# Low halves of every second prefix tile on GpSimd, rounded own decays, a rearranged last RMS, and new orders of work on all engines

### What does this kernel compute?

```python
    log_a = (jax.nn.log_sigmoid(gate_logit) / GLA_GATE_NORMALIZER)   # (B,L,H,dk)
    ...
    cum = jnp.cumsum(la, axis=2)                 # within a chunk of 64
    total = cum[:, :, -1]
    kdec = kc * jnp.exp(total[:, :, None] - cum)
    U = jnp.einsum('bncht,bnchv->bnhtv', kdec, vc)
    G = jnp.exp(total)
    def step(S, inp):
        g, u = inp
        S = g[..., None] * S + u
        return S, S
    ...
    h = h + (jax.nn.silu(hn2 @ w_gate[l]) * (hn2 @ w_up[l])) @ w_down[l]
    return rms_norm(h[:, META_PAD + N_META:], final_norm_w)
```

### What does the change do?

GpSimd makes the remainder x minus its rounded part for prefix tiles 2, 4, 6, 8, 10 and 12, under a semaphore of its own, `x_lo_pool`; VectorE keeps the others. The own log decays are split into high and low parts, and the triangle and chunk columns move from the float32 constants to the rounded ones, so that `own_decays` is made of single-pass products on parts. In the last RMSNorm the 1/D goes into ScalarE's square, the mean is built in one cell, tile 1's second half is scaled and weighted in one operation (without a weighting ahead), ScalarE scales the first half of both tiles, and the last store of a first half is issued from ScalarE's queue. The order of the streams of all engines is new in many places: load order on SyncE, and the order of projections, transposes, logits, prefix sums and value and gate products on TensorE.

```diff
+        def low_on_pool(i):
+            return i % 2 == 0 and 2 <= i < PRE
+        def x_lo_made(i):
+            return (x_lo_pool, i // 2) if low_on_pool(i) else (x_lo_ready, sum(not low_on_pool(j) for j in range(i + 1)))
+        def pool_x_lo(pool, i):
+            pool.wait_ge(x_hi_ready, i + 1)
+            nc.gpsimd.tensor_tensor(x_slot(x_lo, i), x_in[:, (EDGE + 1 + i) % 2, :], x_slot(x_hi, i).bitcast(F32),
+                                    ALU.subtract).then_inc(x_lo_pool, 1)
...
         def own_decays(pe):
-            pe.wait_ge(la_ready, 1)
+            pe.wait_ge(own_lo, 1)
             pe.wait_ge(gq_out, 1)
-            nc.tensor.matmul(bank[:, B_DECAY, :], tri, gb[:], start=True, stop=True)
+            pe.wait_ge(carry_set, 1)
+            for i, la in enumerate((la_hi, la_lo)):
+                nc.tensor.matmul(bank[:, B_DECAY, :], tri, la[:], start=i == 0, stop=i == 1)
             for t in range(OWN):
                 for p in range(2):
                     c = t * 4 + p * 2
-                    ins = nc.tensor.matmul(bank[:, B_LOGIT, c:c + 2], gb[:, t * GK + p * P:t * GK + (p + 1) * P],
-                                           cst[:, C_CHUNK:C_CHUNK + 2], start=True, stop=True)
+                    for i, la in enumerate((la_hi, la_lo)):
+                        ins = nc.tensor.matmul(bank[:, B_LOGIT, c:c + 2], la[:, t * GK + p * P:t * GK + (p + 1) * P],
+                                               carry[:, S_CHUNK:S_CHUNK + 2], start=i == 0, stop=i == 1)
             ins.then_inc(own_decay, 1)
+        def own_split_hi(act):
+            act.wait_ge(la_ready, 1)
+            nc.scalar.activation(la_hi[:], gb[:], ACT.Copy).then_inc(own_hi, 1)
+        def own_split_lo(dve):
+            dve.wait_ge(own_hi, 1)
+            nc.vector.tensor_tensor(la_lo[:], gb[:], la_hi[:].bitcast(F32), ALU.subtract).then_inc(own_lo, 1)
...
-            nc.scalar.activation(junk[:, 0:HALF], x_own[:, t, half * HALF:(half + 1) * HALF], ACT.Square,
+            nc.scalar.activation(junk[:, 0:HALF], x_own[:, t, half * HALF:(half + 1) * HALF], ACT.Square, scale=D ** -0.5,
...
+        def scale_weighted(dve):
+            c = slice(HALF, D)
...
+            nc.vector.tensor_scalar(x_own[:, 0, c], hs[:, 0, c], rs2[:, 1, 0:1], None, ALU.mult).then_inc(fin_ready, 1)
+        def scale_and_store(act, t):
+            c = slice(0, HALF)
...
+            nc.scalar.activation(x_own[:, t, c], hs[:, t, c], ACT.Copy, scale=rs2[:, 1, t:t + 1]).then_inc(act_scaled, 1)
+            if t == OWN - 1:
+                act.wait_ge(act_scaled, OWN)
+                act.dma_start(out[t][:, c], x_own[:, t, c]).then_inc(stored, 16)
+        def scale_and_weight(dve):
+            c = slice(HALF, D)
+            dve.wait_ge(rs2_ready, 2 * OWN)
+            nc.vector.scalar_tensor_tensor(out=x_own[:, 1, c], in0=x_own[:, 1, c], scalar=rs2[:, 1, 1:2], in1=fwb[:, c],
+                                           op0=ALU.mult, op1=ALU.mult).then_inc(fin_ready, 1)
...
 SyncE
                 load_x(sp, 2)
-                sp.dma_start(carry_sb, setup[:, 0:2 * P]).then_inc(carry_in, 16)
                 load_xt(sp, 4)
-                load_xt(sp, 3)
                 load_x(sp, 3)
-                units(N_GG + 1)
                 load_x(sp, 4)
+                units(N_GG + 2)
+                sp.dma_start(carry_sb, setup[:, 0:S_ROW]).then_inc(carry_in, 16)
...
 TensorE
-                key_proj(pe, 10, 0)
                 decay_sums(pe, 2)
-                key_proj(pe, 10, 1)
-                keys_of(11)
+                key_proj(pe, 11, 0)
                 rank_transpose(pe, 4)
+                key_proj(pe, 11, 1)
                 prefix_sum(pe, 4, (1,))
+                logits(pe, 4)
                 prefix_sum(pe, 4, (0,))
-                logits(pe, 4)
...
 VectorE, the end
-                for half in range(2):
-                    final_add(dve, 1, half)
-                final_scale(dve, 0, 0)
-                for half in range(2):
-                    final_weight(dve, 1, half)
-                    h_mean(dve, 1, 1, half)
-                final_scale(dve, 1, 0)
+                final_add(dve, 1, 0)
+                final_add(dve, 1, 1)
+                h_mean(dve, 1, 1, 0)
+                final_weight(dve, 1, 0)
+                h_mean(dve, 1, 1, 1)
+                scale_weighted(dve)
+                scale_and_weight(dve)
```

More of the change, by code:

```diff
@@ L115, in build @@
         cst = alloc("cst", [P, CONSTS])
-        ident, tri = cst[:, C_ID:C_ID + P], cst[:, C_TRI:C_TRI + P]
-        carry = alloc("carry", [P, 2 * P], F32R)
-        later, ones = (carry[:, i:i + P] for i in (S_LATER, S_ONES))
+        ident = cst[:, C_ID:C_ID + P]
+        carry = alloc("carry", [P, S_ROW], F32R)
+        later, ones, tri = (carry[:, i:i + P] for i in (S_LATER, S_ONES, S_TRI))
         n1 = alloc("n1", [P, KT])
@@ L257, in build @@
         down_done, fin_added, stored = sem("down_done"), sem("fin_added"), sem("stored")
-        fin_weighted, fin_ready = sem("fin_weighted"), [sem(f"fin_ready{half}") for half in range(2)]
+        fin_weighted, fin_ready, act_scaled = sem("fin_weighted"), sem("fin_ready"), sem("act_scaled")
         def last_use(g, i):
@@ L406, in load_x @@
             if last > EDGE:
-                sp.wait_ge(x_lo_ready, last - EDGE)
+                sp.wait_ge(*x_lo_made(last - EDGE - 1))
             sp.dma_start(x_in[:, m % 2, :], x[EDGE if m == TILES else m]).then_inc(x_loaded[m % 2], 16)
@@ L1292, in final_weight @@
             nc.vector.tensor_tensor(hs[:, t, c], x_own[:, t, c], fwb[:, c], ALU.mult).then_inc(fin_weighted, 1)
[L1294 to L1304, removed]
+        def scale_weighted(dve):
+            c = slice(HALF, D)
+            dve.wait_ge(fin_weighted, 2)
+            dve.wait_ge(rs2_ready, OWN + 1)
+            nc.vector.tensor_scalar(x_own[:, 0, c], hs[:, 0, c], rs2[:, 1, 0:1], None, ALU.mult).then_inc(fin_ready, 1)
+        def scale_and_store(act, t):
+            c = slice(0, HALF)
+            act.wait_ge(fin_weighted, 2 * t + 1)
+            act.wait_ge(rs2_ready, OWN + t + 1)
+            act.wait_ge(ss2_ready, 2 * OWN + 2 * t + 2)
+            nc.scalar.activation(x_own[:, t, c], hs[:, t, c], ACT.Copy, scale=rs2[:, 1, t:t + 1]).then_inc(act_scaled, 1)
[7 more added lines that the diff above has]
+                                           op0=ALU.mult, op1=ALU.mult).then_inc(fin_ready, 1)
         N_KG, N_GG, N_GV, N_OUT, N_FFN = (UNIT_OF[u] for u in (("kg", 0), ("gg", 0), ("gv", 0), ("out", 0), (("G", 0), 0)))
@@ L1353, in _ @@
                 load_xt(sp, 8)
+                units(N_GG + 1)
                 load_xt(sp, 9)
+                sp.dma_start(gwb[:], gw).then_inc(gw_in, 16)
                 units(N_GG)
@@ L1371, in _ @@
                         sp.dma_start(fwb, fw).then_inc(fw_in, 16)
+                sp.wait_ge(act_scaled, 1)
+                sp.dma_start(out[0][:, 0:HALF], x_own[:, 0, 0:HALF]).then_inc(stored, 16)
                 for t in range(OWN):
-                    for half in range(2):
-                        c = slice(half * HALF, (half + 1) * HALF)
-                        sp.wait_ge(fin_ready[half], t + 1)
-                        sp.dma_start(out[t][:, c], x_own[:, t, c]).then_inc(stored, 16)
+                    sp.wait_ge(fin_ready, t + 1)
+                    sp.dma_start(out[t][:, HALF:D], x_own[:, t, HALF:D]).then_inc(stored, 16)
                 sp.wait_ge(stored, 16 * 2 * OWN)
@@ L1401, in _ @@
                 key_proj(pe, EDGE, 0)
+                rank_transpose(pe, 0)
                 scores(pe, 0)
-                rank_transpose(pe, 0)
+                key_proj(pe, 3, 0)
+                logits(pe, 0)
                 key_proj(pe, EDGE, 1)
-                keys_of(3)
+                prob_transposes(pe, 0)
+                key_proj(pe, 3, 1)
                 scores(pe, 1)
-                logits(pe, 0)
-                prob_transposes(pe, 0)
                 keys_of(4)
@@ L1414, in _ @@
                 rank_transpose(pe, 1)
-                keys_of(5)
+                key_proj(pe, 5, 0)
+                logits(pe, 1)
                 weighted_values(pe, 1)
-                logits(pe, 1)
                 scores(pe, 3)
                 prob_transposes(pe, 2)
+                key_proj(pe, 5, 1)
                 keys_of(6)
+                decay_sums(pe, 0)
                 weighted_values(pe, 2)
-                decay_sums(pe, 0)
                 rank_transpose(pe, 2)
@@ L1517, in _ @@
                 prefix_sum(pe, PRE - 1)
+                gv(1, 0)
+                gv(2, 0)
+                gv(3, 0)
+                edge_sum(pe)
                 gv(0, 1)
+                sum_transposes(pe)
                 gv(1, 1)
[L1520 to L1523, removed]
                 gv(2, 1)
+                gv(3, 1)
                 mix_transposes(pe, 0)
-                gv(3, 1)
                 mix_transposes(pe, 1)
@@ L1658, in _ @@
                 exps(act, 2)
-                split_xt_hi(act, 7)
```

(163 more changed lines are left out.)

161 lines of the change are left out of this document (72 added, 89 removed).

### What does the profiler show before the change?

How to read it: one execution, slowest core, us unless ns; L and a number is a source line. 1 busy time by engine, 2 the same in 40 slices (tenths; PEclk the granted TensorE clock), 3 DMA queues, 4 the chain that set the end, 5 groups by cost and what they waited for, 6 DMA issues and landing times.

```text
span 403.9 us, 5878 instructions; the slowest of 8 cores (402.4 to 403.9 us)
## 1 busy us (share of the span) xinstructions
PE 390.9 (97%) x2225; PEld 330.3 (82%) x2225; DVE 259.4 (64%) x394; ACT 221.4 (55%) x351; POOL 24.6 (6%) x48
## 2 busy tenths in 40 slices
PE   6989999999989999999999999999999999999993
PEld 2779989889879877788888888888888888889982
DVE  3764898878988778478888564464455446446425
ACT  4565788867666567537456545336345444544304
POOL 0001111002011300200100000000000000000001
PEclk9999999999999999999999999999999999999999
DMA  7979575354653148144293975565665656552002
GB/s 200 290 235 254 192 267 192 109 157 155 222 191 143 73 140 277 52 157 132 66 291 135 311 211 181 190 205 157 206 191 176 208 178 193 178 188 99 0 2 104
DMA packets 21771, 69.76 MB, mean 173 GB/s; under 512 B 2800, under 2 KB 4080, under 8 KB 21744
## 3 DMA queue, kind: packets, MB, share of 16 engines
q1 hardware_dynamic: 21024, 68.33, 53.1%
q10 hardware_dynamic: 720, 1.05, 1.0%
HBM read 68.33 MB, written 1.05 MB: 172 GB/s over the span
## 4 chain that ended last, share of the span: by engine, by line
PE 90%; DMA 3%; DVE 2%; SPq 2%; issue 1%; ACT 1%; POOLq 0%; POOL 0%; DVEq 0%; ACTq 0%
PE bank L335 27%; PE bank L337 27%; PE bank L336 27%; DMA stage<-in_w 3%; PE bank L1252 1%; PE bank L689 1%; SPq L448 1%; PE bank L587 1%; PE bank L783 1%; PE bank L851 1%; PE bank L822 1%; SPq L320 0%; PE bank L857 0%; PE bank L566 0%; PE bank L968 0%
## 5 line engine op out<-in xcount | busy, mean ns | idle before, releaser
L312 DVE TENSOR_TENSOR w_lo<-stage,w_hi 128x1024 fp32r<-128x1024 f32 x48 | 58.7, 1225 | 49.8 <-ACT w_hi L303 49.5
L303 ACT ACTIVATE w_hi<-stage 128x1024 fp32r<-128x1024 f32 x48 | 50.8, 1061 | 63.8 <-PE bank L337 63.8
L335 PE MATMUL bank<-w_hi,xo_lo 128*128 128x512 f32 (+1 forms) x192 | 71.7, 373 | 3.1 <-DVE w_lo L330 2.0
L336 PE MATMUL bank<-w_lo,xo_hi 128*128 128x512 f32 (+1 forms) x192 | 70.6, 368 | 0.0
L337 PE MATMUL bank<-w_hi,xo_hi 128*128 128x512 f32 (+1 forms) x192 | 70.6, 368 | 0.0
L312 DVE TENSOR_TENSOR wkg_lo<-stage,wkg_hi 128x1024 fp32r<-128x1024 f32 x26 | 31.6, 1224 | 29.8 <-ACT wkg_hi L303 29.6
L335 PEld LDWEIGHTS bank<-w_hi,xo_lo 128*128 128x128 f32 x192 | 36.2, 188 | 10.9 <-DVE w_lo L330 3.0
L303 ACT ACTIVATE wkg_hi<-stage 128x1024 fp32r<-128x1024 f32 x26 | 27.2, 1060 | 25.5 <-PE bank L337 25.5
L337 PEld LDWEIGHTS bank<-w_hi,xo_hi 128*128 128x128 f32 x192 | 36.2, 188 | 6.1
L336 PEld LDWEIGHTS bank<-w_lo,xo_hi 128*128 128x128 f32 x192 | 36.2, 189 | 5.8
L335 PE MATMUL bank<-wkg_hi,xt_lo 128*128 128x272 f32 (+1 forms) x128 | 39.0, 304 | 0.0
(11 more groups left out here) (210 smaller groups left out, 721.7 us busy)
## 6 DMA issues: line engine op xcount, KB each, us to landing
stage<-in_w SPq DMA_DIRECT2D x86, 512.0 KB, 3.9
x_in<-in_x SPq DMA_DIRECT2D x16, 512.0 KB, 4.1
xt_in<-in_xt SPq DMA_DIRECT2D x14, 512.0 KB, 4.4
stage<-in_w ACTq DMA_DIRECT2D x4, 256.0 KB, 7.4
stage<-in_w SPq DMA_DIRECT2D x4, 256.0 KB, 8.8
x_own<-in_x SPq DMA_DIRECT2D x2, 512.0 KB, 9.4
out<-x_own SPq DMA_DIRECT2D x4, 256.0 KB, 2.2
stage<-in_w SPq DMA_DIRECT2D x2, 408.0 KB, 6.2
```

What stands on the lines that cost most here:

```text
L303: ins = nc.scalar.activation(hi, stage[n % STAGE][:, c], ACT.Copy)
L312: ins = nc.vector.tensor_tensor(lo, stage[n % STAGE][:, c], hi.bitcast(F32), ALU.subtract)
L335: nc.tensor.matmul(o, a_l, b_h, start=first, stop=False)
L336: nc.tensor.matmul(o, a_h, b_l, start=False, stop=False)
```

### How fast was the old version?

| | before |
|---|---|
| time, median of 3 | 408.78 us (408.76 to 421.08) |
| the profiled execution: its own time / span of its slowest core | 405.86 us / 403.9 us |
| spans of the cores | 402.4 to 403.9 us, granted clock 0.996 to 0.998 |
| busy: PE, DVE, ACT, POOL | 390.9, 259.4, 221.4, 24.6 us |
| DMA | 69.76 MB, mean 173 GB/s |
| PE busy in 20 to 60 us, 60 to 100 us | 38.96, 39.93 us |
| PE busy in 100 to 120 us | 18.81 us |
| PE busy in 120 to 395 us | 275.00 us |
| DVE busy in 60 to 100 us, 100 to 120 us | 34.13, 16.82 us |

### What happened to the run time?

The kernel now needs 1.9% more time.

The changed kernel takes 417.22 us (median of 5, from 414.06 us) and the kernel before, over the same number of runs, 409.32 us. The ratio is 1.0187, 95% interval 1.015 to 1.0224: 1.9% slower, some 7.6 us.

A forecast was written before the change was run, and what follows sets the result against it. The prediction took TensorE to bound the kernel almost everywhere. Gaps 1.1, own decays 0.4 and the end 1.0 us sum to 2.5 us of 408.78, so 406.3; possible new gaps made it 406.6 us, range 404.8 to 409.4.

The forecast's parts named there:

- TensorE bounds the kernel: Almost the whole span: TensorE busy 390.9 of 403.9 us; gaps from 20 to 120 us total 2.3 us.
- Six remainders leave VectorE: Remainders of x, 6 times 1.23 us: 7.4 us of VectorE's time freed, otherwise off the path beyond the gaps.
- The subtraction takes 2.6 us on GpSimd: Remainder of x, 128x1024, estimated from 1.29 us for 128x512; prefix sums should seldom wait for it.
- Half of the gaps is won: TensorE's gaps from 20 to 120 us, 2.3 us in all: about half counted as won, 1.1 us.
- Own decays 0.4 us cheaper: Triangle of own decays, 0.86 us: two single-pass products take about half; eight small products becoming sixteen are about even.
- The end 0.7 us earlier, 0.3 us from the second store queue: Last RMSNorm: one weighting ahead of the mean brings the chain 0.7 us earlier; second-queue store may give 0.3 us.
- The strongest way to the other side: SBUF slowdown doubles remainders' 2.6 us; x buffers free later; TensorE waits 1.5 us at four prefix sums: 413 us; 0.03.

### Why was the prediction wrong?

The prediction was 406.6 us, within 404.8 to 409.4 us; the kernel takes 417.22 us.

The main cause of the measured outcome: a subtraction on GpSimd reads SBUF, and while it does, VectorE's operations with two SBUF tensors as inputs do not run. Those are the operations that make the decayed keys and the low parts of keys and log decays, for which TensorE waits next. With GpSimd writing zeros in place of subtracting, orders and waits all kept, the changed kernel came from 1.0187 to 1.0025 times the time of before: 6.6 us of the 7.6 us are those reads (5 to 8 us, with the intervals of both ratios).

What the Trainium skill states on "SBUF — State Buffer", in "Who interferes with whom", is this mechanism: VectorE and GpSimd share a pair of ports under an exclusive lock, and "A DVE instruction with two SBUF inputs contends with a GpSimd instruction that reads SBUF, not with one that only writes it". By that rule the second of two such instructions runs only when the first has let go, and the traces, in which that is at the first one's end, agree in each part: decayed keys that began 0.08 us behind a 2.38 us subtraction took 2.85 us, a subtraction that met VectorE first took 3.91 us, an operation on PSUM input stayed at 0.54 us, and memsets that kept GpSimd occupied for 17.1 us left VectorE's operations at 0.69 and 0.75 us and the time at 407.1 to 407.65 us.

Step by step:

- *TensorE bounds the kernel, and only its gaps, 2.3 us, can be won.* No run contradicts that as a bound on the gain. The mistake was beside it: the list of gaps bounds what can be won and says nothing of what can be lost.
- *Six remainders leave VectorE, 7.4 us of its time.* This is the step that failed. They left, but VectorE's busy time went from 259.4 to 261.6 us, as its other operations were held: decayed keys from 4.8 to 8.9 us in sum, low keys from 4.8 to 6.6, low log decays from 5.2 to 6.6, low parts of scaled weights (24 operations) from 16.7 to 18.1. The prediction's sum took the two engines as independent ("the freed time of VectorE is otherwise off the path") and put nothing for this; the runs give it 6.6 us.
- *The subtraction takes 2.6 us on GpSimd, by doubling a 128x512 multiplication of 1.29 us.* Near: 2.38 us when not disturbed, 2.76 us in the mean. The prediction's conclusion from it, that prefix sums seldom wait for GpSimd, also held; no such wait is listed from 60 to 160 us. Its length mattered in another way, as the time for which VectorE can be held.
- *Half of the gaps is won, 1.1 us.* It did not come. With the remainders taken off VectorE and no reads, the old orders reached the SwiGLU's first gate product at 233.5 us, against 232.3 to 233.2 us in three kernels with VectorE's full load. In the new orders without reads the waits for gate ranks are 1.0 us in all, as before, and one of 0.8 us for the low part of the second norm's output is new.
- *Own decays 0.4 us cheaper.* Right: from the first to behind the last of these products it was 1.74 us (from 55.88 to 57.62 us) and is 1.34 us (from 56.01 to 57.35 us). The triangle gave all of it, the small products stayed at 0.88 us.
- *The end 0.7 us earlier, 0.3 us from the second store queue.* The new order did what was said: from the last square's start to the end of the last scaling 2.57 us, where it was 3.12 us, 0.55 us less. GpSimd's step on the mean began 0.72 us earlier, as forecast, but took 0.72 us in place of 0.55. The 0.55 us did not reach the end of the kernel. From the last square's start to the end of the span it was 6.3 us before and 6.6 us in the changed kernel, and 6.0 us with this part alone put into the kernel before: a gain of 0.3 us at most that shows, within the scatter of this stretch, where 1.0 us was forecast. A likely reason, not tested by itself: before, the first of the four stores left 0.4 us behind the last square's start, now 1.4 us behind it, so that all four drain together.
- *The strongest way to the other side: both engines slow each other, the buffers of x come free later and TensorE waits at four prefix sums, 413 us.* The first half names the cause, with a chance of 0.03 for its outcome. That 413 us is near was luck, as the way there was another: GpSimd's subtractions took 2.76 us in the mean and not twice 2.6, the loads of x waited for low parts about as long as before (47.8 against 49.0 us from 60 to 160 us), and TensorE's waits are for low keys (2.2 us) and low log decays (1.9 us), not for the remainders. Nor did it need anyone to wait for GpSimd: subtractions whose result nobody reads, added to the kernel before, moved the first gate product to 243.0 us, and memsets of the same length in their places left it at 233.2 us.

TensorE's waits are not the whole loss. On the slowest core before and the slowest after, the first gate product is 7.2 us apart (233.3 and 240.5 us). From 60 to 160 us TensorE stands for 1.3 us before and 6.0 us after, and a further 0.8 us is the wait for the second norm's low part, which stays when the reads are gone. The remaining 1.7 us is TensorE's busy time, 390.9 against 392.6 us; what lengthens it stays open.

How the loss would divide in another pairing stays open: in the old orders the reads cost 7 to 9 us (first gate product at 240.5 us with them and 233.5 us without; 415.72 us against 406.05 and 407.17 us before), in the new ones 6.6 us. That is too near to say that the new orders, laid out with GpSimd at work, avoid some of the meetings. With the six remainders back on VectorE in the new orders the kernel took 417.3 us, and 411.1 to 411.7 us with three of them at later places: those orders are laid out for a VectorE without this work, and what they cost with it cannot be told from what the chosen places cost. Whether an order exists that avoids all meetings was not tried.

### What carries over to other kernels?

Before a subtraction goes from VectorE to GpSimd, look at what else VectorE does at that time: every operation with two SBUF inputs can be held for the whole of GpSimd's, here up to 2.2 us on one of 0.69 us, and an operation that was off the critical path comes back as a delay on it. To price that, put memsets of the same length in the place of GpSimd's operations (what they should compute is then missing, so only the time counts): here they gave 6.6 us back.

### What did the runs show of the hardware?

- GpSimd's subtraction of 128x1024 takes 2.38 us alone, VectorE's 1.22 us. The Trainium skill, "GPSIMD Engine Reference", section "Engine selection", has GpSimd about 2 times slower for operations with two inputs; the trace agrees, with 1.95.
- GpSimd's small operations wait too. Taking a mean of 128x1, 0.19 us alone, took 1.70 us at 99.24 us of the changed kernel, while VectorE was making low parts, each from two SBUF tensors, from 99.02 to 100.88 us:

```profile
99.24 1.70 POOL L426 TENSOR_SCALAR ms<-ss 128x1 f32<-128x1 f32 x1 [7.62 <-ACT state L422]
```

- A short stop of TensorE can cost a second time. After it had run for only 0.46 us of 4 us, its granted clock was 0.50 (the lower of its levels, 1.2 GHz) for at least 4 us, and a pass of 128x512 in the chain took 0.43 us in place of 0.23. With GpSimd's remainders alone in the old orders, one core, busy for 2.89 us of the 5 us from 70 us on, had 0.71 in the next 5 us, while another that was as idle had 1.00 throughout.
